# Seam between the two parts of a feed-forward: unit loads, hidden sums and evictions reordered; one convolution moved ahead

### Which function is being tuned?

```python
def swiglu(x, wg, wu, wd):
    return (jax.nn.silu(x @ wg) * (x @ wu)) @ wd
...
for i in range(DEPTH):                        # DEPTH = 1
    x = layer_norm(DEEPNORM_ALPHA * x + 0.5 * swiglu(x, ffn_wg[i, 0], ffn_wu[i, 0], ffn_wd[i, 0]), ln_g[i, 0], ln_b[i, 0])
    mix = token_mix(x, ...)
    x = layer_norm(DEEPNORM_ALPHA * x + mix, ln_g[i, 1], ln_b[i, 1])
    x = layer_norm(DEEPNORM_ALPHA * x + 0.5 * swiglu(x, ffn_wg[i, 1], ffn_wu[i, 1], ffn_wd[i, 1]), ln_g[i, 2], ln_b[i, 2])
    gate = jax.nn.sigmoid(x @ w_ple_gate[i] + b_ple_gate[i])
    x = layer_norm(DEEPNORM_ALPHA * x + gate * (p[i] @ w_ple[i]), ln_g[i, 3], ln_b[i, 3])
...
# in token_mix: keys and queries of the mLSTM memory
qk_a = jax.nn.silu(causal_conv(qk_a, conv_w, conv_b))
# x: 1024 x 1024, FFN_HIDDEN 2816, all float32
```

### What does the change do?

SyncE issues the loads of units 0 to 3 ahead of the last store of down sums, and the last stores of hidden sums behind unit 23 instead of unit 13. GpSimd takes every odd unit from 3 to 13 instead of every third. ScalarE copies the second bank of a gate set before the first silu, and unit 3 behind the last copy of the last up set. TensorE puts the first two banks of the first down step ahead of the last product of the first part. VectorE spreads the remaining combination, hidden products and hidden sums over steps 1 to 7 of the down projection, between evictions; the hidden sums of pair 0 are made one pair later. In the mLSTM stage the convolution of the last keys' second half stands ahead of the first two `p_vector`.

```diff
--- before.py
+++ after.py
@@ -570,13 +570,13 @@
                     load_raw(sp, 2 * i + 3, 0)
                     load_raw(sp, 2 * i + 3, 1)
                 load_down(sp, i)
+            for n in range(4):
+                load_unit(sp, n)
             store_down(sp, FI - 1)
-            for n in range(14):
+            for n in range(4, 24):
                 load_unit(sp, n)
             store_hidden(sp, FI - 1, 0)
             store_hidden(sp, FI - 1, 1)
-            for n in range(14, 24):
-                load_unit(sp, n)
             load(sp, B_V0)
             load(sp, B_V0 + 1)
             for n in range(24, 48):
@@ -589,11 +589,9 @@
 
 
         T1, T2, T3, T4 = range(7, 11)
-        HD_ORDER = [(0, j) for j in (S1, S3, S2, S4)]
+        HD_ORDER = []
         for _i in range(1, FI):
-            if _i > 1:
-                HD_ORDER += [(_i - 1, j) for j in (S1, S3, S2, S4)]
-            HD_ORDER += [(_i - 1, j) for j in (T1, T3, T2, T4)]
+            HD_ORDER += [(_i - 1, j) for j in (S1, S3, S2, S4, T1, T3, T2, T4)]
         HD_ORDER += [(FI - 1, j) for j in (T1, T3, T2, T4, S1, S3, S2, S4)]
         HD_AT = {product: n for n, product in enumerate(HD_ORDER)}
 
@@ -639,7 +637,7 @@
         UNITS = [(g, j, i) for g, pairs in enumerate(GROUPS) for j in range(7) for i in pairs]
         N_UNITS = len(UNITS)
         UNIT_AT = {unit: n for n, unit in enumerate(UNITS)}
-        UNIT_POOL = [n for n in range(N_UNITS) if n % 3 == 2]
+        UNIT_POOL = [n for n in range(N_UNITS) if (n % 2 == 1 and n > 1 if n < 14 else n % 3 == 2)]
         H_AT = {A22: 0, A12: 1, S3: 2, A11: 3, S1: 4, S2: 5, S4: 6}
         D_AT_SUM = {T4: 0, T2: 1, T1: 2, T3: 3}
         SLOTS = [(RING, XR, 2048 * k) for k in range(7)] + [(G2, G2R, 2048 * k) for k in range(6)]
@@ -696,6 +694,10 @@
             if n in UNIT_POOL:
                 return sem("dn_lo_pool"), UNIT_POOL.index(n) + 1
             return sem("dn_lo"), n + 1 - sum(m < n for m in UNIT_POOL)
+
+        def step_lo(k):
+
+            return [n for n, (g, j, _) in enumerate(UNITS) if 7 * g + j == k and n not in UNIT_POOL]
 
         def unit_lo(dve, n):
             hi, lo, plain = unit_slot(n)
@@ -920,7 +922,6 @@
             b_lo(dve, A22, 1)
             b_lo(dve, S3, 0)
             b_lo(dve, S3, 1)
-            hidden_sum(dve, 0, S1, S3, S2, S4)
 
         def copy(act, s, m):
 
@@ -1005,8 +1006,8 @@
                 copy(act, 2 * i, 0)
                 a_hi(act, u, A12)
                 a_hi(act, 2 * i, S4)
+                copy(act, 2 * i, 1)
                 silu(act, i, 0)
-                copy(act, 2 * i, 1)
                 a_hi(act, u, S1, S2, A22, S3)
                 copy(act, 2 * i, 2)
                 if i < FI - 1:
@@ -1024,9 +1025,9 @@
                 if i < FI - 1:
                     a_hi(act, g, S1, S2, A22, S3)
                 else:
-                    unit_hi(act, range(2, 4))
+                    unit_hi(act, range(2, 3))
                 copy(act, u, 2)
-            unit_hi(act, range(4, 24))
+            unit_hi(act, range(3, 24))
             hi_mix(act, B_V0)
             hi_mix(act, B_V0 + 1)
             unit_hi(act, range(24, 48))
@@ -1109,9 +1110,11 @@
                 product(u, A11, A12)
                 product(g, S4)
                 product(u, S1, S2, A22, S3)
+            down_tensor(pe, 0, 0, [0, 1])
             product(N_SETS - 1, S4)
+            down_tensor(pe, 0, 0, [2, 3])
             for g in range(len(GROUPS) - 1):
-                for j in range(7):
+                for j in range(1 if g == 0 else 0, 7):
                     down_tensor(pe, g, j)
             for j in range(6):
                 down_tensor(pe, LAST, j)
@@ -1146,6 +1149,8 @@
                 if i > 1:
                     last_part(i - 1)
                 sum_1_2_4(dve, u)
+                if i == 1:
+                    hidden_sum(dve, 0, S1, S3, S2, S4)
                 down_sums(dve, i - 1)
                 sum_3(dve, u)
                 combine(dve, 2 * i, 1)
@@ -1157,23 +1162,29 @@
                     sum_1_2_4(dve, g)
                     sum_3(dve, g)
             down_sums(dve, FI - 1)
-            for n in range(2):
+            for n in step_lo(0) + step_lo(1):
                 unit_lo(dve, n)
-            first_parts(FI - 1)
-            unit_lo(dve, 3)
-            last_part(FI - 1)
+            i = FI - 1
+            combine(dve, 2 * i + 1, 1)
+            combine(dve, 2 * i + 1, 2)
+            beside = {1: [lambda: combine(dve, 2 * i + 1, 3)], 2: [lambda: hidden(dve, i, 1)], 3: [lambda: hidden(dve, i, 2)],
+                      4: [lambda: hidden_sum(dve, i, S1)], 5: [lambda: hidden_sum(dve, i, S3)],
+                      6: [lambda: hidden_sum(dve, i, S2)],
+                      7: [lambda: hidden(dve, i, 3), lambda: hidden_sum(dve, i, S4)]}
 
             for g in range(len(GROUPS)):
                 for j in range(7):
                     k = 7 * g + j + 2
-                    ahead = [n for n, (a, b, _) in enumerate(UNITS) if 7 * a + b == k and n not in UNIT_POOL]
+                    ahead = step_lo(k)
                     if g == LAST and j >= 4:
                         break
+                    for task in beside.get(k - 2, []):
+                        task()
                     for q in range(4):
                         for n in ahead[q:q + 1]:
                             unit_lo(dve, n)
                         down_evac(dve, g, j, q)
-            for n in (N_UNITS - 2, N_UNITS - 1):
+            for n in step_lo(7 * LAST + 6):
                 unit_lo(dve, n)
             for q in range(4):
                 down_evac(dve, LAST, 4, q)
@@ -2584,7 +2595,8 @@
             qa_vector(dve, range(2, H_A))
             xs_lo(dve, 0)
             xs_lo(dve, 1)
-            keys(3, first_p)
+            keys(3)
+            first_p()
             for h in range(2, H_A):
                 p_vector(dve, h)
             for h in range(H_A):
```

### Where does the old version spend its time?

How to read it: one execution, slowest core, us unless ns; L and a number is a source line. 1 busy time by engine, 2 the same in 40 slices (tenths; PEclk the granted TensorE clock), 3 DMA queues, 4 the chain that set the end, 5 groups by cost and what they waited for, 6 DMA issues and landing times.

```text
span 1249.5 us, 14380 instructions; the slowest of 8 cores (1238.6 to 1249.5 us)
## 1 busy us (share of the span) xinstructions
PE 1201.2 (96%) x5597; PEld 995.3 (80%) x5597; DVE 802.6 (64%) x886; ACT 502.0 (40%) x631; POOL 387.4 (31%) x236
## 2 busy tenths in 40 slices
PE   7999999999999969999999999899999999999996
PEld 5878888888888758888888888888877887878875
DVE  4766565556555468877777388751255565799877
ACT  4533333333334244343325326210143444657654
POOL 4545545546546233535211700101223213000000
PEclk9999999999999979999999999999999999999998
DMA  8655434545343599687742012105244564799993
GB/s 273 200 160 194 156 139 144 173 164 191 131 152 108 182 270 272 185 225 192 197 111 70 19 52 84 35 1 168 84 137 155 185 183 132 239 301 346 335 317 133
DMA packets 61011, 212.26 MB, mean 170 GB/s; under 512 B 7300, under 2 KB 7684, under 8 KB 50960
## 3 DMA queue, kind: packets, MB, share of 16 engines
q1 hardware_dynamic: 59632, 206.53, 52.9%
q10 hardware_dynamic: 1312, 4.81, 1.2%
HBM read 179.02 MB, written 32.24 MB: 169 GB/s over the span
## 4 chain that ended last, share of the span: by engine, by line
PE 82%; DVE 7%; DMA 6%; ACT 2%; POOL 2%; issue 1%; SPq 0%; DVEq 0%
PE banks L1074 10%; PE banks L1075 10%; PE banks L1076 10%; PE banks L408 8%; PE banks L410 7%; PE banks L409 7%; PE banks L741 6%; PE banks L743 6%; PE banks L744 6%; DMA mixer<-in_w_own 5%; PE banks L1650 2%; DVE x_transposed L376 2%; POOL segments L229 2%; PE banks L402 1%; PE banks L1658 1%
## 5 line engine op out<-in xcount | busy, mean ns | idle before, releaser
L229 POOL TENSOR_TENSOR segments<-raw,segments 128x1024 fp32r<-128x1024 f32 x25 | 69.6, 2796 | 226.7 <-ACT segments L224 193.6
L787 POOL TENSOR_TENSOR segments<-sums,segments 128x512 fp32r<-128x512 f32 x60 | 88.0, 1478 | 145.3 <-ACT segments L780 145.3
L1074 PE MATMUL banks<-x_transposed,segments 128*128 128x512 f32 x320 | 124.5, 389 | 0.0
L1075 PE MATMUL banks<-x_transposed,segments 128*128 128x512 f32 x320 | 124.5, 389 | 0.0
L1076 PE MATMUL banks<-x_transposed,segments 128*128 128x512 f32 x320 | 124.5, 389 | 0.0
L224 ACT CAST segments<-raw 128x1024 fp32r<-128x1024 f32 x56 | 58.3, 1048 | 130.5 <-DMA raw<-in_w_split 82.2
L408 PE MATMUL banks<-x_transposed,segments 128*128 128x512 f32 (+1 forms) x256 | 99.2, 387 | 10.8 <-DVE x_transposed L846 9.2
L1074 PE MATMUL banks<-mixer_parts,segments 128*128 128x512 f32 x240 | 95.3, 397 | 11.5 <-ACT mixer L935 7.9
L754 DVE SCALAR_TENSOR_TENSOR x_and_later<-banks,x_and_later 128x512 f32<-128x512 f32 x112 | 76.0, 686 | 47.0 <-PE banks L744 46.8
L409 PE MATMUL banks<-x_transposed,segments 128*128 128x512 f32 (+1 forms) x256 | 97.3, 380 | 0.0
L410 PE MATMUL banks<-x_transposed,segments 128*128 128x512 f32 (+1 forms) x256 | 97.3, 380 | 0.0
(11 more groups left out here) (274 smaller groups left out, 2861.7 us busy)
## 6 DMA issues: line engine op xcount, KB each, us to landing
mixer<-in_w_own SPq DMA_DIRECT2D x36, 1024.0 KB, 17.1
raw<-in_w_split SPq DMA_DIRECT2D x57, 512.0 KB, 3.9
mixer<-in_w_ffn SPq DMA_DIRECT2D x42, 512.0 KB, 6.2
own_weights<-in_w_own SPq DMA_DIRECT2D x12, 1024.0 KB, 17.0
h_sums<-mixer SPq DMA_DIRECT2D x11, 1024.0 KB, 4.2
d_sums<-mixer SPq DMA_DIRECT2D x11, 1024.0 KB, 5.4
raw<-in_w_ffn SPq DMA_DIRECT2D x20, 512.0 KB, 4.2
own_weights<-h_sums SPq DMA_DIRECT2D x39, 256.0 KB, 4.8
```

The source lines that it names most:

```text
L229: nc.gpsimd.tensor_tensor(lo, raw[n % 2], hi, ALU.subtract).then_inc(w_split, 1)
L787: nc.gpsimd.tensor_tensor(lo, src, hi, ALU.subtract).then_inc(sem("f_split"), 1)
L1074: nc.tensor.matmul(bank, wh[:, c], BH[j][:, k, :], start=first, stop=False, skip_group_check=True)
L1075: nc.tensor.matmul(bank, wh[:, c], BL[j][:, k, :], start=False, stop=False, skip_group_check=True)
```

### How long did it take before?

| | |
|---|---|
| time, median of 3 runs | 1253.06 us (1250.78 to 1253.72) |
| the profiled execution's own time | 1251.24 us |
| its span (slowest of 8 cores) | 1249.5 us (cores 1238.6 to 1249.5) |
| TensorE (PE) busy | 1201.2 us, 96% |
| VectorE (DVE) busy | 802.6 us, 64% |
| ScalarE (ACT) busy | 502.0 us, 40% |
| GpSimd (POOL) busy | 387.4 us, 31% |
| HBM traffic | 169 GB/s over the span |
| mean granted TensorE clock | 0.985 to 0.990 on the eight cores |

### What was expected?

The prediction took TensorE, busy 96% of the span, to bound the kernel. From 1253 us it took 17 us at the seam and 4 us at the last keys, giving 1232 us, range 1226 to 1241 us.

### Faster or slower?

New time over old: 0.988, so faster.

| | before | changed |
|---|---|---|
| time, median | 1253.4 us | 1238.1 us |
| ratio of the times | | 0.988, 95% interval 0.9861 to 0.9899 |
| the profiled execution's span | 1249.5 us | 1236.5 us |
| spans of the eight cores | 1238.6 to 1249.5 us | 1219.4 to 1236.5 us |

The change takes 15 us off, 1.2%.

What follows compares the result with a forecast made beforehand.

Steps and rivals of the forecast that it cites:

- 17 us at the seam: Gain forecast at the seam before the down projection: 19 us of TensorE waits and half clock, less 2 us expected to stay.
- 4 us at the last keys: Gain forecast at the last keys: 4 of 5 us, from TensorE's 3.4 us silu wait and 1.6 us of slower matmuls.
- nothing elsewhere: The changed order of silu and copy, and the first hidden sums, were claimed to meet no wait: 0 us.
- only 2 us of the seam's 19 stay: Seam: 7.9 + 1.6 + 4.6 + 5 = 19 us; 2 us expected to stay because VectorE gets fuller in the first group.
- the later hidden sums meet no wait: The first hidden sums, made later by the change, were claimed to meet no wait: 0 us.
- the wait for ScalarE's copy: Seam: TensorE waits 7.9 us for a copy behind copies of two units, whose loads stand behind the 1 MB store.
- The 7.9 us from issue to landing: Seam: the first down-projection unit, loaded behind the 1 MB store of down sums, was claimed to land 7.9 us after issue.
- The strongest way to the other side: Down projection's first group: sums between evictions and GpSimd's extra units delay seven evictions by 3 us each, eating the gain: 1254 us.
- the first eviction stands behind these sums: Seam: TensorE waits 4.6 us for the first eviction, behind the hidden tiles' last products and sums on VectorE.

### Why was the prediction right in direction: 21 us forecast, 15 us measured?

It said 1232 us (1226 to 1241), from 17 us at the seam, 4 us at the last keys and nothing elsewhere; measured were 1238.1 us against 1253.4 before. The range held it. Two steps of the sum were wrong: that only 2 us of the seam's 19 stay, and that the later hidden sums meet no wait.

**The main cause is the place of four unit loads.** The kernel before with only these loads moved ahead of the 1 MB store of down sums took 1241.1 us, 12 us less than the 1253.1 us beside it. The whole change without the part at the keys took 1243.7 us. The intervals of the two ratios to the kernel before overlap (0.989 to 0.9927 and 0.9899 to 0.9946). So everything else that was changed at the seam, together with the later sums of pair 0, shows no gain and may cost up to 3 us. That the wait for ScalarE's copy comes from loads standing behind a store was read rightly: on the slowest core 7.9 us, with about 12 matmuls behind it at 0.43 us instead of 0.23. In the changed kernel ScalarE finds the first two units landed.

Two readings of it were loose. The 7.9 us from issue to landing are those of the second unit, not of the first, as ScalarE's copies of the two units in the kernel before show (core 4; the second unit's last load is issued at 432.64 us):

```profile
437.93 1.04 ACT L692 CAST x_transposed<-own_weights 128x1024 fp32r<-128x1024 f32 x1 [10.32 <-DMA own_weights<-in_w_ffn]
440.58 1.04 ACT L692 CAST x_transposed<-own_weights 128x1024 fp32r<-128x1024 f32 x1 [1.60 <-DMA own_weights<-in_w_ffn]
```

And TensorE's wait of 7.9 us for the copy is the longest of the eight cores: it is 5.0 to 7.9 us, 6.5 us in the mean.

**The keys: read rightly.** Two VectorE operations of 1.2 us between the eviction and the convolution of the last keys held up the silu and with it TensorE, 3.4 us, and the 16 matmuls behind ran at half clock. The prediction counted 4 of 5 us. The change with this part undone was 5.8 us slower by the medians; the 3.4 us wait was back on all cores, and the score matmuls took 4.9 us longer in the mean of the cores. From the last down matmul to the last score matmul the changed kernel gained 4.5 us over the kernel before.

**The seam: all its waits went, and part came back 50 us later.** The prediction held that 2 us of 19 would stay; the seam with the down projection gained 11.8 us and not 17 (mean of the eight cores). From 420 to 480 us TensorE's waits are gone on the slowest core and at most 0.3 us on the others. But the change put the last stores of hidden sums behind unit 23 and at the same time spread those sums over seven steps of the down projection. On the slowest core the last sum is made at 489 us, the in-order queue stands at its store from 484 to 490 us, the DMA engines are 0.13 busy, and unit 24 is issued at 493 us. TensorE then waits 5.3 us at 500 us, with 2.4 us of half clock behind. The prediction had looked at VectorE's fullness but only for delayed evictions; it didn't follow the last sum to the store, and the store to the loads behind it. The strongest way to the other side that it named, all steps delayed by 3 us each, did not come: TensorE has one long wait, not seven.

**The sums of pair 0: "meets no wait, 0" was wrong.** Made one pair later, they are stored later; a copy of ScalarE into the same tiles waits for the store's end at 82.7 us, and TensorE 2.9 to 5.6 us for the copy, in place of one earlier wait of 2.1 us. The loop became 1.8 us longer in the mean. With the sums put back, and the new order of silu and copy kept, this wait went on all cores, so the order is not its cause.

**The two new waits together cost 8 us, but undoing one alone gave nothing back.** With the sums of pair 0 made early again and the last stores of hidden sums put behind unit 29, the kernel took 1229.6 us, and seam and down projection were 17.1 us shorter than before: as much as the prediction wanted of the seam, but by another kernel. With the sums of pair 0 put back alone it took 1238.1 us, with the stores behind unit 29 alone 1239.1 us. In the first case all eight cores had the wait at 500 us (4.4 to 7.4 us), and their loads ran at 228 GB/s from 490 to 500 us instead of 283. In the second the queue ran on, but on the slowest core VectorE was late: a low part of 1.21 us took 3.36 us and a hidden sum of 0.69 us took 2.72 us while GpSimd worked. The page "SBUF — State Buffer" of the Trainium skill, section "Who interferes with whom", states that a VectorE instruction with two SBUF inputs contends with a GpSimd instruction that reads SBUF, and that one with at most one SBUF input, outside the 2-port perf modes, does not. The trace agrees: the evictions, with one of their two inputs from PSUM, took 0.68 us in the same stretch. Why the second edit needs the first is open; on core 4 the last sum was made at 481.8 us with both and at 491.9 us with the stores alone, and the down projection had begun 3.2 us earlier. That the seam is reached later by the wait at 80 us explains a part of these 10 us only.

**The spread pays only beside the other changes.** With all sums of the last pair made before the first eviction, and the rest of the change kept, the wait at 500 us went too, but TensorE waited 8.6 to 11.1 us for that eviction, and seam and down projection took 233.2 us instead of 227.3. The prediction's reading that the first eviction stands behind these sums is right. But the kernel before with the early loads alone makes them there as well, with a wait of 2.1 to 2.9 us and 226.7 us for the same stretch. GpSimd, which the change gives more units to split, worked beside the sums in the first of these kernels (five of VectorE's operations took 9.2 us) and was idle beside the same five in the second (3.3 us). How much of the difference is GpSimd's units and how much TensorE's new order is open.

**The metric is the slowest core.** In the changed kernel the cores' mean span fell by 17.5 us and the slowest one's by 13.0 us. The prediction added waits of one core. At 500 us five cores wait 4.2 to 5.7 us and the other three at most 1.5 us in one wait, and one late core sets the time.

**Some of the closeness is luck.** Of the 17.5 us in the mean, 3.0 us lie behind the last score matmul, in code that the change does not touch and that varies by about as much from run to run. The prediction had no such term; without it the measured time would stand nearer to the upper end of the range.

### What carries over to other kernels?

Where a load is on the path, look at what was issued just ahead of it in the same queue: moving the loads of four units of 512 KB ahead of a 1 MB store took 12 us off, and the reordering of the engines around them showed no gain beyond it. When work that feeds a store is delayed or spread, follow it on: the store's end frees tiles for other engines, and in an in-order queue everything behind the store waits for the last piece of that work. Judge a multi-core change by the waits of all cores, and where a change brings two new waits, undo them in a pair too: here neither alone moved the time, and both together gave 8 us.

### What did the runs show that was not expected?

- A hidden sum of 128x512 takes 0.69 us alone and up to 2.8 us beside GpSimd, a unit's low part 1.21 and up to 3.4 us; evictions out of PSUM stay at 0.68 us. With the stores behind unit 29, VectorE of core 4 was busy 9.5 to 10 us of every 10 from 450 to 490 us.
- At nearly the same DMA share (0.95 and 0.96) one core moved 207 GB/s from 490 to 500 us with the sums of pair 0 put back and 300 GB/s in the changed kernel; the eight cores moved 228 and 283 GB/s each in the mean.
